# Two stages reordered: the first mixer's norm and projections, and the joined attention's turns, in a three-block model

**Trace summary.** The page is one execution under the profiler, slowest core; times in us unless marked ns, Lnnn a source line. Parts: engine busy times, 40 slices in busy tenths (PEclk is TensorE's granted clock), DMA queues, the critical chain, the costliest instruction groups (busy, mean ns, idle before and its releaser), DMA issues.

```text
span 3408.6 us, 60988 instructions
## 1 busy us (share of the span) xinstructions
PE 3244.1 (95%) x19488; PEld 2850.0 (84%) x19488; DVE 2315.8 (68%) x4751; ACT 1877.4 (55%) x3466; POOL 409.5 (12%) x518
## 2 busy tenths in 40 slices
PE   7889999999989999999999989999799999899999
PEld 6779987898978898889888878888679888778887
DVE  3656656565888754674888896666645888896665
ACT  3554446444534535555666695554555666795544
POOL 0200011000000000000333350000001333340000
PEclk9999999999999999999999999999889999999999
DMA  5235553455546462445555505555325555406564
GB/s 199 87 115 192 186 201 100 161 185 178 167 135 203 146 189 96 154 135 181 189 191 189 187 0 190 192 192 195 133 87 181 190 191 188 151 24 204 192 194 150
DMA packets 149255, 547.13 MB, mean 161 GB/s; under 512 B 16650, under 2 KB 16698, under 8 KB 148608
## 3 DMA queue, kind: packets, MB, share of 16 engines
q1 hardware_dynamic: 143136, 521.21, 46.2%
q0 software_dynamic: 5984, 24.08, 2.0%
HBM read 542.01 MB, written 3.20 MB: 160 GB/s over the span
## 4 chain that ended last, share of the span: by engine, by line
PE 64%; issue 19%; DVE 8%; ACT 4%; POOL 4%; POOLq 0%; DMA 0%; ACTq 0%; DVEq 0%
PE bank L549 17%; PE bank L551 17%; PE bank L550 17%; POOL parts L3928 4%; PE bank L3983 3%; DVE ring_low L481 2%; PE bank L1261 2%; PE bank L2218 1%; PE bank L631 1%; PE bank L1409 1%; ACT first_hot_gated L4064 1%; DVE acc L2290 1%; ACT ring_high L475 1%; PE bank L1398 1%; PE bank L2419 1%
## 5 line engine op out<-in xcount | busy, mean ns | idle before, releaser
L481 DVE TENSOR_TENSOR ring_low<-ring,ring_high 128x1024 fp32r<-128x1024 f32 x943 | 1145.4, 1223 | 470.2 <-ACT ring_high L475 466.5
L475 ACT ACTIVATE ring_high<-ring 128x1024 fp32r<-128x1024 f32 x943 | 982.6, 1052 | 118.2 <-PE bank L551 96.7
L3963 PE MATMUL bank<-h_feat,ring_high 128*128 128x512 f32 x2048 | 710.2, 394 | 0.0
L549 PE MATMUL bank<-h_feat,ring_high 128*128 128x256 f32 x1984 | 573.7, 289 | 16.8 <-DVE ring_low L481 11.7
L3964 PE MATMUL bank<-h_feat,ring_low 128*128 128x256 f32 x2048 | 567.3, 277 | 0.0
L550 PE MATMUL bank<-h_feat,ring_low 128*128 128x256 f32 x1984 | 566.6, 286 | 0.0
L551 PE MATMUL bank<-h_feat,ring_high 128*128 128x256 f32 x1984 | 566.3, 285 | 0.0
L549 PE MATMUL bank<-ring_low,hid_high 128*128 128x512 f32 x1280 | 499.3, 390 | 5.2 <-DVE hid_low L4212 3.6
L551 PE MATMUL bank<-ring_high,hid_high 128*128 128x512 f32 x1280 | 499.2, 390 | 0.0
L550 PE MATMUL bank<-ring_high,hid_low 128*128 128x512 f32 x1280 | 499.0, 390 | 0.0
L3963 PEld LDWEIGHTS bank<-h_feat,ring_high 128*128 128x128 f32 x2048 | 384.0, 188 | 89.0
(11 more groups left out here) (554 smaller groups left out, 4257.2 us busy)
## 6 DMA issues: line engine op xcount, KB each, us to landing
ring<-stream SPq DMA_DIRECT2D x994, 512.0 KB, 3.3
row<-rows POOLq DMA_DIRECT2D x15, 512.0 KB, 5.2
bias_c<-bias_by_distance POOLq DMA_DIRECT2D x1, 3072.0 KB, 20.0
x_kept<-x_tok POOLq DMA_DIRECT2D x2, 1024.0 KB, 6.2
x_tok<-x_kept POOLq DMA_DIRECT2D x2, 1024.0 KB, 6.1
bias_a<-bias_by_distance POOLq DMA_DIRECT2D x1, 1536.0 KB, 12.8
x_tok<-x POOLq DMA_DIRECT2D x1, 1024.0 KB, 5.6
mem<-mem POOLq DMA_DIRECT2D x1, 1024.0 KB, 9.9
```

What stands on the lines that cost most here:

```text
L475: A.activation(self.high[:, g % HIGH, :], self.ring[:, g % RING, :], ACT.Copy).then_inc(self.rounded, 1)
L481: V.tensor_tensor(self.low[:, g % RING, :], self.ring[:, g % RING, :], self.high[:, g % HIGH, :].bitcast(F32), ALU.subtract).then_inc(self ...
L549: T.matmul(out, lh, rl, start=start, stop=False, **kw)
L3963: T.matmul(out[:, :], wh[:, at], c.ht_both[:, :, n, :], start=n == 0, stop=False, skip_group_check=True)
```

**Starting point.**

| what | before |
|---|---|
| time, median of 3 runs | 3408.76 us |
| the profiled execution: its time, its span | 3410.78 us, 3408.6 us |
| PE busy | 3244.1 us (95%) |
| DVE busy | 2315.8 us (68%) |
| ACT busy | 1877.4 us (55%) |
| chain that ended last: PE, issue, DVE, ACT | 64%, 19%, 8%, 4% |

**Computes.**

```python
def even_mixer(h, w_in, ...):                       # first block, h = rms_norm(x, g[0])
    z = h @ w_in
    q_a, c_kv, q_i, k_i, w_i, q_b, k_b, v_b = jnp.split(z, _split_points(EVEN_SIZES), axis=-1)
    c_kv = rms_norm(c_kv, a_kv_norm)
    o_a = dsa_attention(...)       # q_lat = q_a @ w_uk; score = sum_h relu(q_i k_i) w_i; top 64 keys; softmax
    o_b = diff_attention(...)
    return jnp.concatenate([o_a, o_b], axis=-1) @ w_out

def mla_moba_mixer(x, positions, ...):              # third block, the joined attention
    xn = rmsnorm_3(x, norm_mix)
    c_q, c_kv, k_pe, q_d, k_d, v_d = split_cols_3(xn @ w_in, [Q_LORA, KV_LORA, C_ROPE, D_W, D_W, D_W])
    q_c = (rmsnorm_3(c_q, cq_norm) @ w_uq).reshape(B, S, C_HEADS, C_QK)
    kv_c = (rmsnorm_3(c_kv, ckv_norm) @ w_ukv).reshape(B, S, C_HEADS, C_NOPE + C_V)
    k_c = jnp.concatenate([kv_c[..., :C_NOPE], broadcast(k_pe)], axis=-1)
    q_c, k_c = rmsnorm_3(q_c, mla_q_norm), rmsnorm_3(k_c, mla_k_norm)       # per head, width 192
    q_c, k_c = (concatenate([t[..., :C_NOPE], rope(t[..., C_NOPE:], positions)], axis=-1) for t in (q_c, k_c))
    o_c = causal_attention(q_c, k_c, v_c, C_QK ** -0.5)
    q_d, k_d = rmsnorm_3(q_d, moba_q_norm), rmsnorm_3(k_d, moba_k_norm)     # per head, width 128
    o_d = moba_attention(q_d, k_d, v_d, D_HEAD_DIM ** -0.5)
    return jnp.concatenate([out_c, out_d], axis=-1) @ w_out
```

**Modification.** In the first mixer the order of the weight stream and of the projections is: index queries, index keys, latent, index weights, attention queries; the latent's turns stand after the second and fourth attention query tile. The bias table's eviction moves behind the norm's roots, the identity is loaded ahead of the column table, `ones` is made at once, and ScalarE makes a Sqrt before it waits for any load but that. In the joined attention the turn of the block queries and the third projection stand ahead of the turns of keys and queries; ScalarE rounds and VectorE splits tiles at other points, some of them between a mean and its root; two of the four per-head norms sum their squares on ScalarE (one ACTIVATE a head with an accumulator) in place of one large Square and VectorE's reduction; and rope works on both token halves in one instruction. The arithmetic is the same but for the order of these sums.

```diff
--- before.py
+++ after.py
@@ -173,11 +173,11 @@
         out.append(z.reshape(1, P, D))
 
     w = a["ev_w_in"][0]
-    narrow(w[:, 512:640])
+    tiles(w[:, 640:1152])
     ki = w[:, 1152:1216]
     tiles(np.concatenate([ki, ki], 1))
+    narrow(w[:, 512:640])
     narrow(pad(w[:, 1216:1224]))
-    tiles(w[:, 640:1152])
     tiles(w[:, 0:512])
     per_head(a["ev_a_w_uk"][0], True)
...
@@ -658,6 +658,8 @@
             self.act_root(A, t)
             if self.sums:
                 self.side.act_at(A, 1 + 2 * t, self.next_tile)
+        if self.behind:
+            self.behind(A)
         for j in range(KT):
             high = self.dst[0][:, j, :]
             if self.gained:
@@ -875,18 +877,18 @@
 class Narrow:
 
 
-    def __init__(self, c, src, ready, by="act"):
-        self.c, self.src, self.ready = c, src, ready
+    def __init__(self, c, src, ready, by="act", bank=0):
+        self.c, self.src, self.ready, self.bank = c, src, ready, bank
...
@@ -1450,6 +1457,10 @@
         T.matmul(c.ps[0][0:28, :], self.tab[0:32, :], self.oh[0:32, :], start=True, stop=True).then_inc(self.made.sem, 1)
 
     def act(self, A):
+        pass
+
+    def act_copy(self, A):
+
         A.wait_ge(*self.made.end())
         A.activation(self.sb[0:28, :], self.c.ps[0][0:28, :], ACT.Copy, scale=-1.0).then_inc(self.copied.sem, 1)
 
...
@@ -1621,18 +1635,15 @@
         self.st8 = c.room("stat", [P, 8])
         self.h = c.room("h", [P, KT, S])
         self.joined = c.span("joined", 1)
-        self.p_ckv = Narrow(c, self.h, self.joined.end())
+        self.p_ckv, self.p_wi = (Narrow(c, self.h, self.joined.end(), bank=b) for b in (1, 2))
+        self.p_qa = Proj(c, 4, c.ht, self.norm.end(), banks=(3, 0, 1, 2))
         self.rms = Rms(c, NT, P, self.st8)
         self.ckv_scaled = c.span("latent_scaled", NT)
-        self.t_ckv = Turn(c, 1, lambda j, t: self.ckv[:, t, :], "dve")
+        self.t_ckv = Turn(c, 1, lambda j, t: self.ckv[:, t, :], "dve", banks=(4,))
         self.ckv_back, self.ckv_made = c.span("turned", 1), c.span("latent_made", 1)
-        self.before_back = c.hand_over({1: self.ckv_made.end()})
+        self.before_back = c.hand_over({5: self.ckv_made.end()})
         self.kiT, self.wi = c.room("kiT", [P, S]), c.room("wi", [P, NT, P])
         self.qiT, self.qaT = c.room("qiT", [P, 4, S]), c.room("qaT", [P, 4, S])
-        self.p_ki = Proj(c, 1, c.ht, self.norm.end())
-        self.p_wi = Narrow(c, self.h, self.joined.end())
-        self.p_qi = Proj(c, 4, c.ht, self.norm.end())
-        self.p_qa = Proj(c, 4, c.ht, self.norm.end())
 
         self.qlT = c.room("qlT", [P, 8, S])
         self.g_uk = c.tiles(1)
@@ -1700,19 +1711,24 @@
     def pe(self, T):
         c = self.c
         self.norm.pe(T)
+        self.p_qi.pe(T)
+        self.p_ki.pe(T)
         self.p_ckv.pe(T)
+        self.p_wi.pe(T)
+        for j in range(2):
+            self.p_qa.pe(T, j)
         self.t_ckv.pe(T, self.ckv_scaled.end())
+        for j in range(2, 4):
+            self.p_qa.pe(T, j)
         T.wait_ge(*self.t_ckv.out.end())
-        T.wait_ge(*self.before_back[1])
+        T.wait_ge(*self.before_back[5])
         for t in range(NT):
-            ins = T.transpose(c.ps[1][:, t * P:(t + 1) * P], self.ckvT[:, t * P:(t + 1) * P], c.ident[:, :])
+            ins = T.transpose(c.ps[5][:, t * P:(t + 1) * P], self.ckvT[:, t * P:(t + 1) * P], c.ident[:, :])
         ins.then_inc(self.ckv_back.sem, 1)
-        self.p_ki.pe(T)
-        self.p_wi.pe(T)
-        self.p_qi.pe(T)
-        self.p_qa.pe(T)
 
         T.wait_ge(*self.p_qa.out.end())
+        for b in range(4):
+            T.wait_ge(*self.before_uk[b])
         T.wait_ge(*c.ready(self.g_uk))
         w = c.weights(self.g_uk)
         for h in range(8):
@@ -1758,18 +1774,20 @@
     def act(self, A):
         c, a = self.c, self.c.a
         self.norm.act(A)
+        for j, ps in self.p_qi.on_act(A):
+            A.activation(self.qiT[:, j, :], ps, ACT.Copy).then_inc(self.p_qi.out.sem, 1)
+        for j, ps in self.p_ki.on_act(A):
+            A.activation(self.kiT[:, :], ps, ACT.Copy).then_inc(self.p_ki.out.sem, 1)
+        c.round_through(A, self.p_qa.g + 1)
         A.activation(self.ckv[:, :, :], self.p_ckv.on_act(A), ACT.Copy).then_inc(self.p_ckv.out.sem, 1)
         A.wait_ge(*self.p_ckv.out.end())
         self.rms.act(A, lambda i: self.ckv[:, i, :], lambda i: c.work[:, 0, i * P:(i + 1) * P])
+        A.activation(self.wi[:, :, :], self.p_wi.on_act(A), ACT.Copy).then_inc(self.p_wi.out.sem, 1)
+        for j, ps in self.p_qa.on_act(A):
+            A.activation(self.qaT[:, j, :], ps, ACT.Copy).then_inc(self.p_qa.out.sem, 1)
         A.wait_ge(*self.ckv_back.end())
-        A.activation(self.ckv[:, :, :], c.ps[1][:, 0:S].rearrange("p (t n) -> p t n", t=NT),
+        A.activation(self.ckv[:, :, :], c.ps[5][:, 0:S].rearrange("p (t n) -> p t n", t=NT),
                      ACT.Copy).then_inc(self.ckv_made.sem, 1)
-        for j, ps in self.p_ki.on_act(A):
-            A.activation(self.kiT[:, :], ps, ACT.Copy).then_inc(self.p_ki.out.sem, 1)
-        A.activation(self.wi[:, :, :], self.p_wi.on_act(A), ACT.Copy).then_inc(self.p_wi.out.sem, 1)
-        for p, dst in ((self.p_qi, self.qiT), (self.p_qa, self.qaT)):
-            for j, ps in p.on_act(A):
-                A.activation(dst[:, j, :], ps, ACT.Copy).then_inc(p.out.sem, 1)
         c.round_through(A, self.g_uk + AHEAD)
         A.wait_ge(*c.done(self.g_uk))
         for b in range(4):
@@ -1807,17 +1825,19 @@
     def dve(self, V):
         c, v = self.c, self.c.v
         self.norm.dve(V)
+        c.split_through(V, self.p_qi.g + 2)
         V.wait_ge(*self.norm.end())
         V.tensor_tensor(self.h[:, :, :], c.ht[0][:, :, :].bitcast(F32), c.ht[1][:, :, :].bitcast(F32),
                         ALU.add).then_inc(self.joined.sem, 1)
+        c.split_through(V, self.p_qa.g + 1)
         self.rms.dve(V)
         V.wait_ge(*v.last())
         for t in range(NT):
             V.tensor_scalar(self.ckv[:, t, :], self.ckv[:, t, :], self.st8[:, t:t + 1], None,
                             ALU.mult).then_inc(self.ckv_scaled.sem, 1)
+        self.p_qa.split_ahead(V)
         for j, ps in self.t_ckv.each(V):
             V.tensor_scalar(self.ckvT[:, :], ps, col(c, "akv"), None, ALU.mult).then_inc(self.t_ckv.out.sem, 1)
-        self.p_qa.split_ahead(V)
         c.split_through(V, self.g_uk + AHEAD)
         for h in range(8):
             V.wait_ge(*self.relu.at(h))
@@ -3499,24 +3519,28 @@
 class HeadNorm:
 
 
-    def __init__(self, c, x, n, width, gain_at, squares, after=None):
+    def __init__(self, c, x, n, width, gain_at, squares, after=None, summed=False):
+
 
         self.c, self.x, self.n, self.width, self.gain_at, self.after = c, x, n, width, gain_at, after
-        self.stat = c.room("head_stat", [P, 16])
-        self.rms = HeadRms(c, NT * n, width, self.stat, squares)
+        self.stat, self.sq, self.summed = c.room("head_stat", [P, 16]), squares, summed
+        self.rms = Rms(c, NT * n, width, self.stat) if summed else HeadRms(c, NT * n, width, self.stat, squares)
         self.normed = c.span("heads_normed", NT * n)
 
     def act_square(self, A):
         if self.after:
             A.wait_ge(*self.after)
+        if self.summed:
+            return self.rms.act_squares(A, lambda i: self.x[:, i // self.n, i % self.n, :],
+                                        lambda i: self.sq[:, i * self.width:(i + 1) * self.width])
         self.rms.act_square(A, view(self.x, 0, [[1, NT * self.n * self.width]]))
 
     def act_root(self, A):
         self.rms.act_root(A)
 
-    def dve(self, V):
+    def dve(self, V, between=None):
         c, n, x = self.c, self.n, self.x
-        self.rms.dve(V)
+        self.rms.dve(V, between)
         V.wait_ge(*c.v.last())
         for i in range(NT * n):
             y = x[:, i // n, i % n, :]
...
@@ -3623,17 +3647,18 @@
         self.kc_made = c.span("mla_k_made", 4)
         after = None
         self.norms = []
-        for x, width, at in ((self.qkv[0], P, 384), (self.kc, 192, 192), (self.qc, 192, 0), (self.qkv[1], P, 512)):
-            self.norms.append(HeadNorm(c, x, 4, width, at, self.squares, after))
+        for x, width, at, summed in ((self.qkv[0], P, 384, False), (self.kc, 192, 192, False), (self.qc, 192, 0, True),
+                                     (self.qkv[1], P, 512, True)):
+            self.norms.append(HeadNorm(c, x, 4, width, at, self.squares, after, summed))
             after = self.norms[-1].rms.mean.end()
         c.row_free = self.norms[3].normed.end()
-        self.turned = c.span("rope_done", 4)
+        self.turned = c.span("rope_done", 2)
+        self.t_q = Turn(c, 4, lambda j, k: self.qkv[0][:, k, j, :], "act", banks=(5, 7, 1, 3))
+        self.w_qkv.append(Wide(c, c.ht, 512, ready, first=0))
         self.turns = []
         for x, nope, pe, scale in ((self.kc, self.kn, self.kp, 1.0), (self.qc, self.qn, self.qp, -192 ** -0.5)):
```

(81 more changed lines are left out.)

**Predicted.** The kernel was taken as TensorE-bound nearly everywhere, with gains only where TensorE stands still or runs at the lower clock. 12 us at the start plus 12 us in the joined attention made 24, so 3385 us, range 3373 to 3397.

**After the run.** The edit saved 1.1% of the run time.

The changed kernel takes 3370.93 us (median of 4 runs, 3367.02 to 3375.97) against 3408.72 us (4 runs); the ratio is 0.9887, 95% interval 0.9870 to 0.9904: 38 us faster, where 24 were forecast, and 2 us below the stated range.

What follows compares the result with a forecast made beforehand.

Steps and rivals of the forecast that it cites:

- the 12 us for the joined attention: Around the joined attention's projections: new order and sooner tile splits remove 12 of 15.9 us of TensorE waits.
- 15.9 us of waits: Joined attention: TensorE waited 8.0 us for ScalarE's evictions of turned keys and 7.9 us for split tiles.
- 16 evictions at some 0.4 us: Joined attention: evictions left bare after the moved projection, a deduction from the 15.9 us.
- per-head sums: Joined attention: ScalarE pays some 2 us for them, a deduction from the 15.9 us.
- The start, 12 us forecast.: First 70 us of the kernel: TensorE stands still or runs at the lower clock there; 12 us taken as gain.
- the earlier norm: Start: Sqrt loaded early, bias copy behind the roots; norm begins about 4 us sooner, one load less, some 5 us.
- the other 7 us: Start: the part of its 12 us estimated for the new order of the projections.
- load the Sqrt table twice: Start: ScalarE loads the Sqrt table again in the middle of the norm, 1.28 us, a load the change would save.
- Slower, at a chance of 0.04,: Whole kernel: the outcome that the change makes it slower, chance 0.04, beside faster 0.90 and within 0.2% 0.06.

**Why the direction was right and the size too small.**

The forecast was 3385 us from two terms of 12 us, with a range of 3373 to 3397; measured were 3370.93. In the profiled executions the first mixer gained 14.5 us, the joined attention 21.9 us, and 4.4 us more came off between the two. So the joined attention exceeded its term by 9.9 us. The other two excesses, 2.5 and 4.4 us, are about what those places varied by without a change (2.4 and up to 8.7 us), so that the time fell just below the range and not just inside it is in part chance.

**The main cause.** The joined attention lost nearly all of TensorE's waits and with them the stretches at the lower clock. From the first product of its latent projection to the first score ("the stretch") it took 87.3 us before and 65.4 us after. TensorE's idle time there went from 19.7 to 5.1 us, and the same 283 instructions took 60.3 in place of 67.6 us at a granted clock of 1.00 in place of 0.86. It takes both halves of the change: the third projection in front of the turns (transposes) of keys and queries, and weight tiles rounded by ScalarE and split by VectorE sooner. The stretch in us:

| | turns first | projection first |
|---|---|---|
| tiles, sums and rope as before | 87.3 (85.0 in a second kernel) | 82.6 |
| tiles, sums and rope new | 75.2 | 65.4 |

With the order alone the projection that was moved up waited for its own tiles (12.9 us of split waits, 7.9 before). With the tiles alone in time, TensorE waited 7.4 and 2.6 us at the turns. With only the points of rounding and splitting put back the stretch was 81.8 us, so beside the new order they hold 16.4 of the 17.2 us between 82.6 and 65.4. The root of the query norm moved together with them, and the two weren't separated. 87.3 is the profiled kernel before; 85.0 is the same joined attention behind the new start. The difference lies mostly in the first 5 us, where the clock was 0.69 and 1.00 in the same code, and all other kernels of the table had the full clock there. Like against like, the order alone is thus worth 2.4 us, the rest alone 9.8 and both together 19.6.

**The term that was mis-sized.** It is the 12 us for the joined attention: it measured 21.9 us. The forecast counted 15.9 us of waits (8.0 for evicted turns, 7.9 for split tiles) and took 12, as 16 evictions at some 0.4 us would be left bare and ScalarE would pay 2 us for per-head sums. These deductions make 8.4 us, not the 3.9 that were taken off, so the 12 doesn't follow from its own terms. The waits did go (to 0 and 0.3 us), and so did one of 1.1 us that wasn't counted. Bare evictions and sums together cost 2.0 us (the wait in front of the first score grew from 1.5 to 3.5 us). In all 14.6 us of idle time went, 2.6 more than forecast.

The larger part was put at nothing: the sum for the joined attention has no term for the clock, though the prediction began by saying that the change can win where TensorE runs at the lower clock. In the 20 us stretches of the kernel before that hold its waits of 2.8, 5.2 and 8.0 us (2420 to 2440, 2440 to 2460 and 2460 to 2480 us) the clock was granted at 0.83, 0.91 and 0.74 of full speed; right behind the first wait it was 0.50 for 6.2 us. In the changed kernel the whole stretch ran at 1.00, and the busy time fell by 7.3 us. About 1.4 of these are the slow head of the stretch (an estimate from 16 against 22 instructions in 5 us), which also came and went without a change; 5.9 us remain against the old joined attention with a quick head (66.14 us busy, now 60.26).

With products that change nothing put into those three waits of the kernel before, the clock was granted at 0.98 and the kernel's own products took 5.5 us less, while the waiting stayed (21.5 us without work). So in this stretch the clock came back because TensorE was kept busy, without any other part of the change: 0.98 with the fillers against 0.86. No whole-run time shows it: that kernel's ratio to the kernel before was 0.9997 (0.9981 to 1.0014).

**The start, 12 us forecast.** Some 5 us of it are the earlier norm. For the other 7 us, the author's estimate for the new order of the projections, no run shows the term; in its place the runs showed that the order holds some 9 to 10 us (below). In the kernel before the clock was granted at 0.57 in the 6.5 us of the first `Narrow` product (26.6 to 33.1 us) and at 1.00 in the second, and TensorE was busy for 1.33 of the 4.7 us behind the first. The sum was right in direction and near in size: 14.5 us in the profiled pair (the queries' last product evicted at 71.1 and 56.6 us), about 12 between four kernels on one chip (old start 68.7 and 68.8, new start 56.8 and 56.4). So 2.4 of the 14.5 us may be no more than variation. In the profiled pair the transposes started at 12.36 in place of 16.12 us and ended 4.9 us sooner. From there to the last eviction the time fell by 9.6 us: TensorE's idle time from 8.4 to 3.8 us, its busy time from 40.0 to 35.0, with a granted clock of 0.91 in place of 0.65 in the first 20 us of it. With the same code for the start that clock was 0.83 in two other traces, so the old start doesn't always lose as much to it. With the earlier norm alone the last eviction came at 67.0 us, 4.1 us sooner than in the profiled kernel before but only 1.7 sooner than in the other two with the old start; the order of the projections holds some 9 to 10 us. The norm's 5 us are thus not shown. Nor did the kernel before load the Sqrt table twice there, as the prediction has it: its load at 10.92 us stood in front of the bias copy and the one at 14.05 us in front of the first Sqrt, and the changed kernel has only the one at 0.73 us.

The windows from the end of the transposes to the last eviction, first of the kernel before:

```profile
22.70:42.30 19.60, 12.31 (x58) 11.32 (x58) 7.49 (x12) 4.51 (x12) 0.00 (x0) 0.65 0.59 219
42.30:71.10 28.80, 27.71 (x229) 27.17 (x228) 9.80 (x8) 11.04 (x17) 0.00 (x0) 1.00 0.52 164
```

and of the kernel after:

```profile
17.80:37.60 19.80, 16.04 (x122) 16.05 (x122) 10.36 (x12) 7.76 (x14) 1.66 (x2) 0.91 1.02 385
37.60:56.60 19.00, 18.98 (x163) 18.77 (x162) 7.13 (x10) 7.93 (x16) 0.00 (x0) 1.00 0.51 174
```

**Slower, at a chance of 0.04,** did not come. The granted clock was 0.65 in the attention's first 24.5 us, and 0.65 in the same 24.5 us before too. ScalarE's evictions in a row held up the first score by 3.5 us, against 1.5 us before.

**What stays open.** From the first product of the attention queries with `w_uk` in the first mixer to the joined attention no code changed, yet that stretch is 4.4 us shorter in the profiled execution after (2328.7 us against 2333.1, from 57.4 to 2386.1 and from 71.6 to 2404.7). In the six other kernels it was 2332.4 to 2341.1 us. So it varies by more than this without a change, and no cause was looked for. Nor is it known what the summed squares and the whole rope are worth beside early tiles, or how the root of the query norm and the tiles share their 16.4 us.

**What to carry to other kernels.**

Where an in-order engine waits several times in one stage, look in the trace at the granted clock behind each wait. If it is below 1.00 there (here it was 0.50 for 6.2 us behind the first wait), count the work at the full clock as well, and add the difference to the waits that a reordering removes: here that was about three tenths of the stretch's gain. A projection moved up to cover a wait needs its weights prepared sooner too: here the order alone gained 2.4 to 4.7 us of the stretch and both together 19.6 to 21.9. Check what the preparing engines do in that time before counting on it. The bare evictions at the end of the row cost only what stuck out behind the products (2.0 us more than before), not their sum of some 6 us. And before a gain of a few us is split between two parts of a change, look at how much the unchanged place differs between traces: here it was 2.4 us at the start and 2.3 us in the stretch.

**What the runs showed that was not expected.**

Products that add zeros to the accumulator served as well as products of the identity. In the 5 us behind the wait of 5.2 us the kernel before was granted 0.66,

```profile
2455.11:2460.11 5.00, 4.59 (x13) 3.48 (x14) 4.76 (x15) 1.16 (x2) 0.00 (x0) 0.66 0.00 0
```

and the kernel with 19 products on zeros in that wait (38 instructions in 4.40 us) was granted 1.00:

```profile
2455.90:2460.90 5.00, 3.46 (x14) 2.60 (x15) 4.76 (x15) 0.85 (x1) 0.00 (x0) 1.00 0.15 48
```

The clock during the wait itself tells nothing: it was 1.00 in the kernel before as well.

The attention's first 24 us or so were granted 0.60 to 0.65 in seven of the eight traces, whether the wait in front of them was 1.5 or 3.5 us, and 0.79 behind the fillers. Why it falls there was not looked into.

Also, the first transposes started at 12.36 us though their diagonal was ready at 10.56; the profile names the diagonal of the other token half, but the bias copy, which holds the same bank, ended at 12.22 us. So moving that copy behind the roots, which freed ScalarE for the norm, seems to cost some 1.5 us again (TensorE stood idle for 1.52 us there). No run took it away, so this is read from the code and the times only.
